# Sliding-window steps, value turns and mLSTM heads on other weight chunks, in a hybrid decoder step

**Trace summary.** One profiled execution on the slowest core, in us unless ns is written; L12 is line 12 of the kernel. 1 busy time (PEld: TensorE's weight loads), 2 busy tenths in 40 slices (PEclk: granted clock), 3 DMA queues, 4 the chain that ended last, 5 costly groups with the idle time before them and its releaser, 6 DMA issues.

```text
span 1337.4 us, 27593 instructions
## 1 busy us (share of the span) xinstructions
PE 1320.4 (99%) x10144; PEld 1297.3 (97%) x10144; DVE 860.1 (64%) x1316; ACT 633.6 (47%) x922; POOL 111.6 (8%) x155
## 2 busy tenths in 40 slices
PE   7999999999999999999999999999999999999999
PEld 7999989989999989999999999999999999999999
DVE  7767888775765469776444776445777445677443
ACT  7675666677444466443333444333434333444331
POOL 0022001110523113001000001000001000000000
PEclk9999999999999999999999999999999999999999
DMA  9985445645846976547645457754456754445553
GB/s 380 322 234 188 138 142 185 213 158 199 304 156 194 296 284 231 184 154 291 237 166 164 158 173 260 258 167 162 157 173 230 287 167 162 166 157 195 174 164 127
DMA packets 77692, 272.72 MB, mean 204 GB/s; under 512 B 8604, under 2 KB 17644, under 8 KB 75952
## 3 DMA queue, kind: packets, MB, share of 16 engines
q1 hardware_dynamic: 59184, 215.49, 47.1%
q0 software_dynamic: 18304, 56.31, 12.7%
q10 hardware_dynamic: 144, 0.09, 0.0%
HBM read 259.11 MB, written 13.77 MB: 204 GB/s over the span
## 4 chain that ended last, share of the span: by engine, by line
PE 88%; DVE 6%; ACT 2%; issue 2%; DMA 2%; SPq 0%; DVEq 0%; ACTq 0%
PE g L544 84%; PE m L544 3%; DVE arena L1483 1%; DMA raw<-in_stream 1%; DVE wlo L1497 1%; DVE arena L1480 1%; ACT arena L1006 1%; ACT whi L1024 1%; DVE b_lo L1483 0%; DMA arena<-in_memT 0%; DVE small L1758 0%; PE m L769 0%; DVE small L1480 0%; ACT b_hi L1006 0%; DVE arena L1476 0%
## 5 line engine op out<-in xcount | busy, mean ns | idle before, releaser
L1497 DVE TENSOR_TENSOR wlo<-raw,whi 128x1024 fp32r<-128x1024 f32 x388 | 476.9, 1233 | 309.3 <-ACT whi L1024 288.4
L1024 ACT ACTIVATE whi<-raw 128x1024 fp32r<-128x1024 f32 x388 | 409.0, 1059 | 460.8 <-PE g L544 398.6
L544 PE MATMUL g<-a_hi,whi 128*128 128x288 f32 x1632 | 354.1, 298 | 0.9 <-ACT a_hi L1006 0.9
L544 PE MATMUL g<-a_lo,whi 128*128 128x288 f32 x1632 | 349.4, 295 | 0.0
L544 PE MATMUL g<-a_hi,wlo 128*128 128x288 f32 x1632 | 348.5, 295 | 0.0
L544 PE MATMUL g<-b_hi,whi 128*128 128x288 f32 x1344 | 289.2, 297 | 1.1 <-DVE arena L1480 1.0
L544 PE MATMUL g<-b_lo,whi 128*128 128x288 f32 x1344 | 288.0, 295 | 0.0
L544 PE MATMUL g<-b_hi,wlo 128*128 128x288 f32 x1344 | 286.4, 294 | 0.0
L544 PEld LDWEIGHTS g<-a_hi,whi 128*128 128x128 f32 x1632 | 260.9, 188 | 5.0 <-issue 2.0
L544 PEld LDWEIGHTS g<-a_hi,wlo 128*128 128x128 f32 x1632 | 261.7, 187 | 0.0
L544 PEld LDWEIGHTS g<-a_lo,whi 128*128 128x128 f32 x1632 | 261.5, 188 | 0.0
(11 more groups left out here) (187 smaller groups left out, 777.2 us busy)
## 6 DMA issues: line engine op xcount, KB each, us to landing
raw<-in_stream SPq DMA_DIRECT2D x388, 512.0 KB, 3.5
arena<-v_scratch POOLq DMA_DIRECT2D x8, 2048.0 KB, 13.8
arena<-in_state_C POOLq DMA_DIRECT2D x16, 512.0 KB, 11.8
arena<-in_kdT POOLq DMA_DIRECT2D x8, 512.0 KB, 9.8
arena<-in_cache_mem_v POOLq DMA_DIRECT2D x8, 512.0 KB, 9.1
out_s_C<-arena POOLq DMA_DIRECT2D x8, 512.0 KB, 5.6
arena<-in_xT SPq DMA_DIRECT2D x4, 576.0 KB, 8.4
arena<-in_memT SPq DMA_DIRECT2D x4, 512.0 KB, 7.2
```

The costliest lines, as they stand in the source:

```text
L544: return pe.matmul(out, lhsT, rhs, start=start, stop=stop, skip_group_check=True)
L1024: act.activation(whi[:, s], raw[:, s], ACT.Copy).then_inc(sem["hi_done"], 1)
L1497: dve.tensor_tensor(wlo[:, s], raw[:, s], f32(whi[:, s]), SUB).then_inc(sem["chunk_split"], 1)
```

**Old kernel.**

| what | value |
|---|---|
| time, median of three | 1340.34 us |
| the profiled execution's own time | 1339.22 us |
| its span | 1337.4 us |
| TensorE matmuls busy (PE) | 1320.4 us, 99% |
| VectorE busy (DVE) | 860.1 us, 64% |
| ScalarE busy (ACT) | 633.6 us, 47% |
| chain that ended last | PE 88%, DVE 6%, ACT 2%, issue 2%, DMA 2% |

**Computes.**

```python
# one projection feeds both head groups
proj = rms_norm(x, p['norm_mix']) @ p['w_in']          # 2048 -> 4360
qk_m, v_m, o_m, ig, fg, q_a, k_a, v_a = split(proj)
qk_m = silu(causal_conv(qk_m))                         # 4 taps
# mLSTM, 4 heads (k 128, v 256); D holds the cumulated log gates under a causal mask
s   = einsum('bhtd,bhsd->bhts', qc, kc) * exp(D - m_t)
num = w_inter * einsum('bhtd,bhde->bhte', qc, C) + einsum('bhts,bhse->bhte', s, vc)
den = w_inter * einsum('bhtd,bhd->bht', qc, n) + sum(s)
h   = rms_norm(num / maximum(abs(den), exp(-m_t))) * sigmoid(o_m)
# sliding-window attention, 16 heads of 64, window 128, with sinks and relative bias
a   = softmax(concat([q k^T / 8 + bias, sink]))[..., :Lk] @ v
x   = x + concat([h, a]) @ p['w_out']
# then memory cross-attention and a squared-ReLU MLP (2048 -> 8192 -> 2048)
```

**Modification.** The starts of the sliding steps become a list, `SWA_AT`, with gaps of three or four chunks. The first six value tiles are turned one at a time, each after a chunk of its own, in bank M[2], which otherwise holds the turned probabilities. Their waits change with the bank: a value turn waits for the copy of the probabilities (`pw_out`) and for the copies of the value tile before it (`v_out`); the wait of the scores for the value copies goes to the turn of the probabilities. Heads start at chunks 63, 67, 71 and 75, and `m_expo` of the next head moves to the chunk of `m_root`.

```diff
+SWA_AT = (33, 37, 40, 43, 47, 50, 54, 57, 60)
-V_BEFORE = {2: 4, 5: 8, 7: 12}
-V_AFTER = (2, 5, 7)
+V_BEFORE = {2: 4, 4: 8, 6: 12}
+V_TURNED = (1, 1, 3, 3, 5, 5)
+HEAD_AT = 63
@@ v_bank
-            return M[i % 2] if i < 6 else M[3 * (i % 2)]
+            return M[2] if i < 6 else M[3 * (i % 2)]
@@ beside
-        for t in range(9):
+        for t, at in enumerate(SWA_AT):
             if t:
-                beside[33 + 3 * t].append(("swa_probs", t - 1))
+                beside[at].append(("swa_probs", t - 1))
             if t < 8:
-                beside[33 + 3 * t].append(("swa_scores", t))
-                beside[34 + 3 * t] += [("swa_exp", t), ("swa_norm", t)]
+                beside[at].append(("swa_scores", t))
+                beside[at + 1] += [("swa_exp", t), ("swa_norm", t)]
             if t:
-                beside[34 + 3 * t].append(("swa_out", t - 1))
+                beside[at + 1].append(("swa_out", t - 1))
@@
-        for g, c in enumerate((38, 46, 53, 60)):
-            if g < 3:
-                beside[c] += [("v_turn", 2 * g), ("v_turn", 2 * g + 1)]
-        beside[58].append(("m_expo", 0))
-        beside[59] += [("m_exps", 0), ("m_zero",)]
+        for i, c in enumerate((38, 39, 45, 46, 52, 53)):
+            beside[c].append(("v_turn", i))
+        beside[HEAD_AT - 2].append(("m_expo", 0))
+        beside[HEAD_AT - 1] += [("m_exps", 0), ("m_zero",)]
         for h in range(MH):
-            at = 60 + 5 * h
+            at = HEAD_AT + 4 * h
@@
-            beside[at + 4].append(("m_expo", h + 1))
+            beside[at + 3].append(("m_expo", h + 1))
@@ TensorE, swa_scores
-                if t in V_BEFORE:
-                    pe.wait_ge(sem["v_out"], V_BEFORE[t])
@@ TensorE, swa_probs
                 pe.wait_ge(sem["prob"], t + 1)
+                if t + 1 in V_BEFORE:
+                    pe.wait_ge(sem["v_out"], V_BEFORE[t + 1])
@@ TensorE, v_turn
                 if i < 6:
-                    pe.wait_ge(sem["sw_max"], V_AFTER[i // 2])
+                    pe.wait_ge(sem["pw_out"], V_TURNED[i])
+                    pe.wait_ge(sem["v_out"], 2 * i)
```

**Predicted.** The prediction took TensorE, 99% busy, to bound the kernel. Minus 2.5 us of removed gaps plus about 2.2 us of new waits meant no measurable change: 1340.0 us, range 1337.6 to 1342.4.

**Effect.** Change in run time: +0.38%.

The changed kernel takes 1344.59 us (median of seven runs, 1343.28 to 1345.80) against 1340.16 us for the kernel before in the same series. The ratio of the runs is 1.0038, 95% interval 1.0029 to 1.0047 (the quotient of the two medians is 1.0033): 0.3 to 0.4% slower, and above the predicted range. The three slowest of the seven runs (1344.87 to 1345.80 us) are those with a mean granted clock of 0.996 or 0.997; the profiled one had 0.999.

What follows compares the result with a forecast made beforehand.

Steps and rivals of the forecast that it cites:

- TensorE bounds this stage, and only gaps before 191 us can be saved: Sliding-step and head stage: TensorE 99% busy, never idle from 191 us on, so moving steps or heads saves nothing there.
- Three gaps, 2.54 us in all, go away: TensorE idle ahead of first and fourth probability turns and second value pair: 0.65, 0.71 and 1.18 us removed.
- The first value pair waits 1.4 to 2.5 us for the copy of its even tile: Odd tile in the shared bank waits for ScalarE's exponentials (step at chunk 37), then its even-tile copy: 1.4 to 2.5 us.
- The later pairs wait 0 to 0.6 us each: Later value pairs in the shared bank: a chunk more time, but a weight split ahead of the copy; 0 to 0.6 us each.
- Heads: 0 to 1 us: Closer heads: turn of scaled h still fits, gates run about 0.8 us later against TensorE; 0 to 1 us in all.
- The way to the slower side: all pairs and each later head wait, 1343.5 us: All three value pairs wait, each later head about 1 us for its gate: about 1343.5 us; slower by over 0.2%, chance 0.13.
- Minus 2.5, plus about 2.2: Whole kernel: idle gaps removed against new waits of value pairs and heads, summed to no measurable change.

**Why the prediction was wrong.**

The main cause of the loss: TensorE sits idle for 4.43 us ahead of the fifth value turn, because VectorE copies that tile out of its bank only after the norm of a sliding step (2.0 us of work behind a wait of 1.1 us for ScalarE's exponentials) and a convolution gate (0.5 us); and the next weight chunk then runs at half clock for most of its length, 4.70 us instead of 3.19. With the copy alone put ahead of these two the gap was 0.72 us and the kernel as fast as the one before (ratio 0.9995, interval 0.9986 to 1.0005, where the changed kernel has 1.0038).

- *TensorE bounds this stage, and only gaps before 191 us can be saved.* Right for what can be saved: with the heads alone moved TensorE is busy for 77.00 of 77.00 us in their stretch, and that run took the time of the kernel before (ratio 0.9999). But the stage behind 191 us can be made slower, and that is where the loss arose.
- *Three gaps, 2.54 us in all, go away.* Right: the first and fourth turns of probabilities and the second value pair start without a wait in the kernel after.
- *The first value pair waits 1.4 to 2.5 us for the copy of its even tile.* Right in kind, too large: 0.80 us. The estimate took 9.3 us from the scores to the end of the exponentials, from a step in which VectorE also had convolution work. In the step at chunk 37 it has none of that: the scores end at 148.2 us and the last exponential pass at 155.7 us, 7.5 us.
- *The later pairs wait 0 to 0.6 us each.* This is the step that failed. It priced only the waits that the change adds, on the shared bank, and those cost the later pairs nothing. It left out the wait that stood there already: the tile has to have left its matmul bank. The second pair meets that wait in time, since the step at chunk 43 puts its norm beside chunk 44, behind the copy. The third doesn't: the new list starts a step at chunk 50, so the norm falls beside chunk 51, ahead of the copy, while the turn itself moves from chunk 53 to chunk 52. In the kernel before, TensorE turned the pair at 219.5 us and VectorE copied its two tiles from 218.2 to 219.1 us, so there was under 1 us to give away for the first tile. With the pair turned a chunk later and VectorE's order left as in the change, the gap was 1.25 us and the ratio 1.0007. With the copy put first the third pair still waited 0.72 us for it, just above the range of the step; and in no run did the second tile of a later pair wait for the shared bank.
- *Nothing was said of the clock.* After 4.43 us of idle time the granted clock was 0.50 from 217 to 220 us, the lower of the two levels, 1.2 GHz, and was back at 1.00 in the stretch from 221 us. With the gap filled by 40 extra turns of the identity matrix (4.53 us of work that computes nothing needed) the clock stayed at 1.00, the next chunk took 3.19 us and TensorE's time between the same two instructions on either side of the change, near 55 and 470 us, was 1.52 us shorter than in the changed kernel, in one execution of each; the ratio, 1.0028 against 1.0038, has intervals that overlap. So some 1.5 us of the loss is the gap's second price. The Trainium skill (TensorE: Matmul & The Clock Gate, section "Part 1: The HAM clock gate") says that the throttled state is the default and that activity releases it. The trace agrees: 0.50 behind the idle gap, 1.00 again after the matmuls that followed it, and no other lasting level.
- *Heads: 0 to 1 us.* Right, at its lower end: no wait of TensorE was found there in the kernel after.
- *The way to the slower side: all pairs and each later head wait, 1343.5 us.* The time came near, the cause didn't: two pairs waited, no head did, and five sixths of the new idle time (4.43 of 5.23 us) was the one copy.
- *Minus 2.5, plus about 2.2.* The prediction's own terms have their middles at 1.95, 2 x 0.3 and 0.5 us, about 3.0 us and not 2.2; with that the forecast would have been some 1340.8 us, still inside its range. The slip is not what made it wrong.

The mechanism is one of order within an engine. VectorE sat idle from about 212.0 to 213.07 us, waiting for the exponentials, while the copy of a tile whose matmuls were done at 207.2 us stood behind the norm and the gate in its order; the copy began at 215.61 us. The Trainium skill (PSUM — Partial Sum Buffer, section "Engine vs sequencer instructions") says that the queues of ScalarE and VectorE are strictly first in, first out. The trace agrees: in that idle time the copy did not run ahead of the norm.

What stays open: whether the change with the copy ahead of the norm is faster than the kernel before. Its gaps add up to 1.52 us (0.80 and 0.72) where the kernel before had 2.54, so about 1 us would be due. In one execution of each, TensorE's time between the two instructions near 55 and 470 us is 1.02 us shorter (413.90 against 414.92 us); the interval of plus and minus 0.1% on the times can't show that. It is also not shown where the three slowest executions of the changed kernel, with the clock at 0.996 and 0.997 in the mean, lost more than the profiled one.

**What to carry to other kernels.**

When a consumer is moved earlier, look at every wait it has, those that the change doesn't touch as well, and for each at what stands ahead of the producer in its own engine's order; a list that moves one kind of side work can slip a waiting instruction in front of another's result. A bank or buffer that is shared more tightly is the visible risk, and here it cost 0.80 us; the order on VectorE cost 4.43 us. On a kernel bound by TensorE, price an idle gap together with the clock that may follow it: here 4.43 us of idle time brought another 1.5 us. And where whole times differ by less than their spread, compare the stretch between two instructions on either side of the change.

**What was not expected of the hardware.**

The clock didn't fall in the gap but behind it: it was granted at 1.00 while TensorE sat idle and read 0.50 for the three microseconds after work had resumed. Gaps of 0.72, 0.80 and 1.25 us were followed by no such stretch. Near 50 us, ahead of everything that the change moves, a gap of 2.08 us in the kernel after was followed by 1.00, and one of 2.34 us, in the profiled execution with the copy put first, by 0.50 to 0.52 from 52 to 55 us; that stretch cost 1.5 us (6.32 against 4.79 us for the same work). These runs don't show at what length the clock falls. With 40 turns of the identity in the gap, 4.53 us with nothing else on TensorE, the clock stayed at 1.00.
